# Eight adaLN products moved from the layer-0 output projection into the raw-weight stage ahead of it

**Trace summary.** The page is one execution under the profiler, slowest core; times in us unless marked ns, Lnnn a source line. Parts: engine busy times, 40 slices in busy tenths (PEclk is TensorE's granted clock), DMA queues, the critical chain, the costliest instruction groups (busy, mean ns, idle before and its releaser), DMA issues.

```text
span 2393.2 us, 35560 instructions
## 1 busy us (share of the span) xinstructions
PE 2307.1 (96%) x12570; PEld 1969.7 (82%) x12570; DVE 1778.7 (74%) x2217; ACT 952.0 (40%) x1101; POOL 204.3 (9%) x177
## 2 busy tenths in 40 slices
PE   5999999899999999999899999998999999999998
PEld 3668887788888888888778888787888888888887
DVE  6755779988878887788986666598887566665667
ACT  2011353444333433344455545434433344433443
POOL 0000004300000000000521101151000000000014
PEclk9999999999999999999999999999999999999999
DMA  9998669577777777777766666476776555555554
GB/s 374 422 396 314 271 246 342 222 302 282 274 274 291 278 290 276 275 287 281 276 244 246 237 250 243 167 296 233 278 290 224 186 193 190 182 189 193 188 198 158
DMA packets 86616, 619.79 MB, mean 259 GB/s; under 512 B 10264, under 2 KB 10520, under 8 KB 11544
## 3 DMA queue, kind: packets, MB, share of 16 engines
q1 hardware_dynamic: 85680, 617.79, 68.2%
q10 hardware_dynamic: 872, 1.15, 0.1%
HBM read 616.80 MB, written 2.10 MB: 259 GB/s over the span
## 4 chain that ended last, share of the span: by engine, by line
PE 85%; DVE 8%; DMA 4%; issue 2%; ACT 1%; SPq 0%; DVEq 0%; POOL 0%; POOLq 0%; ACTq 0%
PE ps L1116 45%; PE ps L1114 11%; PE ps L1119 11%; PE ps L1066 7%; DMA adaw<-ada_dram 4%; PE ps L1053 3%; DVE wlow L667 3%; DVE adaw L675 3%; PE ps L1030 1%; PE ps L1032 1%; PE ps L1077 1%; ACT whigh L489 1%; DVE work L705 0%; PE ps L1083 0%; PE ps L1261 0%
## 5 line engine op out<-in xcount | busy, mean ns | idle before, releaser
L489 ACT ACTIVATE whigh<-raw 128x1024 fp32r<-128x1024 f32 x704 | 744.6, 1060 | 1099.8 <-PE ps L1116 1059.7
L667 DVE TENSOR_TENSOR wlow<-raw,whigh 128x1024 fp32r<-128x1024 f32 x704 | 878.9, 1266 | 365.7 <-ACT whigh L489 357.3
L1116 PE MATMUL ps<-hn,whigh 128*128 128x512 f32 x3232 | 1018.2, 396 | 0.4 <-DVE wlow L667 0.3
L1116 PE MATMUL ps<-mid,whigh 128*128 128x512 f32 x1856 | 588.0, 396 | 10.9 <-DVE wlow L667 10.9
L1116 PEld LDWEIGHTS ps<-hn,whigh 128*128 128x128 f32 x3232 | 493.2, 189 | 1.1 <-issue 1.0
L1114 PE MATMUL ps<-hn,wlow 128*128 128x256 f32 x1616 | 449.8, 278 | 0.0
L1119 PE MATMUL ps<-hn,wlow 128*128 128x256 f32 x1616 | 448.1, 277 | 0.0
L675 DVE CUSTOM_DVE_ANT_0 adaw<-adaw,cact 128x2048 f32<-128x2048 f32 x156 | 360.4, 2311 | 24.0 <-DMA adaw<-ada_dram 23.6
L1114 PEld LDWEIGHTS ps<-hn,wlow 128*128 128x128 f32 x1616 | 303.3, 188 | 73.9
L1119 PEld LDWEIGHTS ps<-hn,wlow 128*128 128x128 f32 x1616 | 303.8, 188 | 69.2
L1116 PEld LDWEIGHTS ps<-mid,whigh 128*128 128x128 f32 x1856 | 284.6, 189 | 15.6 <-issue 9.8
(11 more groups left out here) (213 smaller groups left out, 1478.7 us busy)
## 6 DMA issues: line engine op xcount, KB each, us to landing
raw<-wts_dram SPq DMA_DIRECT2D x386, 1024.0 KB, 4.8
adaw<-ada_dram SPq DMA_DIRECT2D x156, 1024.0 KB, 6.7
adaw_more<-ada_dram SPq DMA_DIRECT2D x20, 1024.0 KB, 9.4
raw<-ada_dram SPq DMA_DIRECT2D x16, 1024.0 KB, 12.5
work<-wts_dram SPq DMA_DIRECT2D x6, 1024.0 KB, 11.2
x<-xT_dram SPq DMA_DIRECT2D x4, 512.0 KB, 11.6
out_dram<-x SPq DMA_DIRECT2D x4, 512.0 KB, 2.7
cact<-c_row_dram SPq DMA_DIRECT2D x1, 1024.0 KB, 4.9
```

The source lines that it names most:

```text
L489: act.activation(whigh[:, (2 * s + h) % 4, :], raw[:, s, h * HALF:(h + 1) * HALF], ACT.Copy)\
L667: dve.tensor_tensor(wlow[:, half, :], raw[:, s, h * HALF:(h + 1) * HALF], whigh[:, half, :].bitcast(F32), ALU.subtract).then_inc(S["low_re ...
L1116: ins = pe.matmul(ps[:, s, :], whigh[:, half, w], src[:, kk, :, :], start=kk == 0, stop=kk == kts - 1, skip_group_check=True)
```

**Starting point.**

| what | value |
|---|---|
| time, median of 3 runs | 2394.79 us (2394.68 to 2396.49) |
| time of the profiled execution | 2395.07 us |
| its span in the profile | 2393.2 us |
| mean granted TensorE clock | 0.992 of full speed |
| TensorE (PE) busy | 2307.1 us, 96% |
| VectorE (DVE) busy | 1778.7 us, 74% |
| ScalarE (ACT) busy | 952.0 us, 40% |
| GpSimd (POOL) busy | 204.3 us, 9% |
| DMA | 619.79 MB, mean 259 GB/s |
| chain that ended last | PE 85%, DVE 8%, DMA 4%, issue 2% |

**Task.**

```python
def reference(...):
    c_act = jax.nn.silu(c)
    for layer in range(DEPTH):                                   # DEPTH = 2, D_MODEL = 2048
        j = layer // 2
        shift, scale, gate = jnp.split(c_act @ ada_w[layer, 0] + ada_b[layer, 0], 3, axis=-1)
        hn = rmsnorm(x, norm_g[layer, 0]) * (1.0 + scale[:, None, :]) + shift[:, None, :]
        if layer % 2 == 0:
            y = rglru_mlstm_mixer(hn, ab_w_in[j], ab_w_out[j], ...)   # ends in mix @ w_out
        else:
            y = stick_breaking_mixer(hn, sb_w_qkv[j], sb_w_out[j])
        x = x + gate[:, None, :] * y
        shift, scale, gate = jnp.split(c_act @ ada_w[layer, 1] + ada_b[layer, 1], 3, axis=-1)
        hn = rmsnorm(x, norm_g[layer, 1]) * (1.0 + scale[:, None, :]) + shift[:, None, :]
        x = x + gate[:, None, :] * swiglu(hn, ffn_w1[layer], ffn_w3[layer], ffn_w2[layer])
    return rmsnorm(x, final_g)
```

**Patch.** The raw-weight stage takes 42 units instead of 34, and the bodies of `out0` take 2, 2, 2 and 0 instead of 4, 4, 4 and 2. The order and the number of all units, 192, stay. The added units fall to slots 0, 2, 5, 10, 17, 19, 22 and 23 of the stage. All six buffers take turns for the first 36 units of the stage instead of the first 30; the units after them use the two buffers of adaw. The last four are loaded in slots 21 and 22, each when the unit two before it is done; before, the last two were loaded together in slot 21. ScalarE's wait before the first splits moves likewise, from 30 units of the stage done to 36.

```diff
--- before.py
+++ after.py
@@ -69,7 +69,7 @@
 STORED = {"q": (0, 0, 0, 8, float(DH) ** -0.5), "k": (4, 0, 4, 8, 1.0)}
 FULL = ("o", "x_branch", "y_branch")
 
-FULL_UNITS = (1, 2, 1, 2, 2, 2, 1, 2, 1, 2, 1, 2, 1, 1, 1, 1, 1, 1, 2, 1, 2, 2, 1, 1)
+FULL_UNITS = (2, 2, 2, 2, 2, 3, 1, 2, 1, 2, 2, 2, 1, 1, 1, 1, 1, 2, 2, 2, 2, 2, 2, 2)
 FULL_PE = {0: [("gate_sums", None)], 1: [("gate_rows", None)], 3: [("head", 0)], 5: [("head", 1)], 7: [("head", 2)], 9: [("head", 3)],
            11: [("head", 4)], 12: [("lru", 0)], 13: [("head_roots", None)], 14: [("lru", 1)], 15: [("mlstm_out", None)],
            16: [("lru", 2)], 18: [("lru", 3)]}
@@ -87,7 +87,8 @@
             20: [("lru_end", 3), ("lru_out", 2), ("lru_out", 3)], 21: [("lru_out", 4)], 22: [("lru_out", 5)],
             23: [("lru_out", 6)], 24: [("lru_out", 7)]}
 FULL_RING = 6
-FULL_LOADS = 7
+FULL_RINGED = 36
+FULL_LOADS = 9
 
 
 def run_stream(eng, body, between):
@@ -135,10 +136,10 @@
     between("prologue", None)
     for j in range(6):
         body(IN0 + j, FULL[j // 2], 0, j % 2, 0, 0)
-    body(OUT0, "out0", 0, 0, 33, 4, True)
-    body(OUT0 + 1, "out0", 0, 1, 35, 4)
-    body(OUT0 + 2, "out0", 0, 2, 37, 4)
-    body(OUT0 + 3, "out0", 0, 3, 39, 2)
+    body(OUT0, "out0", 0, 0, 37, 2, True)
+    body(OUT0 + 1, "out0", 0, 1, 38, 2)
+    body(OUT0 + 2, "out0", 0, 2, 39, 2)
+    body(OUT0 + 3, "out0", 0, 3, 40, 0)
     between("norm", 1)
     ffn(FFN0, 0)
     between("norm", 2)
@@ -312,9 +313,10 @@
         def full_place(u):
 
             k = u - EARLY
-            slot = k % FULL_RING if k < 5 * FULL_RING + 2 else k % 2
+            slot = k % FULL_RING if k < FULL_RINGED else k % 2
             if slot < 2:
-                return adaw[:, slot, :], ada_loaded[slot], EARLY_LOADS + (k // FULL_RING if k < 5 * FULL_RING + 2 else FULL_LOADS - 1)
+                return adaw[:, slot, :], ada_loaded[slot], EARLY_LOADS + (k // FULL_RING if k < FULL_RINGED
+                                                                          else FULL_RINGED // FULL_RING + (k - FULL_RINGED) // 2)
             return adaw_more[:, slot - 2, :], more_loaded[slot - 2], k // FULL_RING
 
         def start_place(k):
@@ -343,7 +345,7 @@
 
                 place, loaded, _ = full_place(u)
                 k = u - EARLY
-                if k < 2 or k >= 5 * FULL_RING + 2:
+                if k < 2 or k >= FULL_RINGED + 2:
                     sp.wait_ge(S["unit_done"], u - 2 + 3)
                 elif k >= FULL_RING:
                     sp.wait_ge(S["unit_done"], u - FULL_RING + 3)
@@ -356,11 +358,10 @@
                     sp.dma_start(raw[:, s, :], wts[n * CH + s + CH + KT, :, :]).then_inc(weight_loaded[s], 16)
                     for u in full_units(n * CH + s):
                         ahead = u + FULL_RING
-                        if ahead < EARLY + 5 * FULL_RING + 2:
+                        if ahead < EARLY + FULL_RINGED + 2:
                             load_unit(ahead)
-                    if n * CH + s == 21:
-                        for u in range(EARLY + 5 * FULL_RING + 2, EARLY + sum(FULL_UNITS)):
-                            load_unit(u)
+                        elif u >= EARLY + FULL_RINGED and u + 2 < EARLY + sum(FULL_UNITS):
+                            load_unit(u + 2)
 
             def body(n, kind, q, i, pair, units, fresh=False, inner={}):
                 if kind in FULL:
@@ -483,7 +484,7 @@
                 for h in range(2):
 
                     if isinstance(n, int) and n == OUT0 and s < 2:
-                        act.wait_ge(S["unit_done"], EARLY + 5 * FULL_RING + 2)
+                        act.wait_ge(S["unit_done"], EARLY + FULL_RINGED + 2)
                     else:
                         act.wait_ge(S["halves_multiplied"], n * 8 + 2 * s + h + 1)
                     act.activation(whigh[:, (2 * s + h) % 4, :], raw[:, s, h * HALF:(h + 1) * HALF], ACT.Copy)\
```

**Forecast.** The prediction took DVE as the limit in layer 0's output projection. Its terms, -9.1 - 2 + 1.5 = -9.6, rounded to -9.5 us, gave 2385.3 us, range 2381.5 to 2390.5.

**After the run.** The edit hardly moved the run time (-0.46%).

The changed kernel took 2383.85 us (median of 6 runs, 2383.57 to 2385.42) against 2394.49 us (median of 6 runs) before: 10.6 us less, a ratio of 0.9954 with a 95% interval of 0.9944 to 0.9964. The profiled execution took 2383.70 us, its span is 2381.6 us against 2393.2.

A forecast was written before the change was run, and what follows sets the result against it.

The forecast's parts named there:

- The pace of the projection: Output projection of layer 0: with 6 products left it reaches layer 1's pace, 76.4 instead of 85.5 us, -9.1 us.
- The norm behind the projection: Between the last splits and the norm's reciprocal: a moved product of 2.69 us no longer stands there, counted as -2 us.
- The start of the projection: Last four products of the raw-weight stage, loaded one by one, push the projection's second split and last RG-LRU tiles: +1.5 us.
- The raw-weight stage takes the 18 us of DVE work for nothing: Raw-weight stage: eight added products, 18 us of DVE work, nearly all vanish in DVE's idle time and the loads' lead.
- The strongest way to slower: Raw-weight stage: 8.4 MB moved forward saturate DMA, all 21.4 us of raw weights reach TensorE's path, 2405 us; chance of slower 0.05.

**Why the prediction was right, and which of its steps was mis-sized.**

The changed kernel took 2383.85 us where 2385.3 us was forecast (range 2381.5 to 2390.5), 10.6 us less than before instead of 9.5. The main cause is shown: VectorE's (DVE's) time in the output projection of layer 0 had set TensorE's pace there. With only eight DVE products put back into that projection, without any load, the kernel took 2396.69 us, which is the time before (ratio 1.0005, 0.9995 to 1.0015). With the old order and all its loads kept, but eight of the products cut to 128 of 2048 columns, it took 2383.87 us (ratio 0.9955), the whole gain, while DMA moved 373 GB/s in the projection against 316 before. So the eight loads moved along with the work had no measurable part in the gain.

**The pace of the projection, forecast -9.1 us: right.** It was taken from the sister stage, the same projection in layer 1 with 8 instead of 14 products, which took 76.4 us from the first residual update to the last product against 85.5 us in layer 0. The changed kernel took 76.13 us (-9.4). Over 75 us of the stage TensorE went from 68.28 to 75.00 us busy and DVE from 74.26 to 66.73.

**The norm behind the projection, forecast -2 us: mis-sized, -3.94 us.** From the end of TensorE's last product to the first one of the FFN it took 10.31 us before and 6.37 us after. The forecast took a part of the single 2.69 us product that stands in front of the norm's reciprocal. But two chains ended there almost together: the product on DVE, at about 458.2 us, and the squares on GpSimd, late because DVE was late with the last updates of x, which were through ScalarE's root at 457.4 us. With the product in the way but the updates in time (two units kept in the last body) the stretch took 9.50 us; with no product in the way but the updates late (four products put back, the last of them ahead of those updates) 8.47 us; with neither 6.37. Of the last, 0.51 us is TensorE's clock, as four small products of the norm took 0.71 us there and 1.22 in the other three; without it the stretch is 6.88 us. So updates in time alone save 0.8 us, no product in the way alone 1.8, and both together 3.4, more than the 2.7 that the two add up to. These are single profiled executions. A rule that I tried behind the forecast, that the product is worth only the 1.06 us by which the wait for the reciprocal shrank (1.70 to 0.64), failed for the same reason: with the updates in time, the product in the way made the stretch 2.6 us longer (9.50 against 6.88).

**The start of the projection, forecast +1.5 us: the mechanism right, the size near, +0.94 us, with 0.21 us more to the first update.** The product squeezed in ahead of the second split pushed it: TensorE waited 1.22 us for the first product instead of 0.27. From the start of the raw-weight stage to that product it took 208.67 us against 207.73; four kernels whose stage held 42 units show 208.59 to 208.76 (the changed one among them), and the kernel with the old stage of 34 units and eight short products in the projection 207.83. With the 0.21 us the two come to 1.15; the 1.5 us of the forecast had no working behind them.

**The raw-weight stage takes the 18 us of DVE work for nothing: right.** TensorE stayed busy 50.00 of 50.00 us in each window from 150 to 350 us, in both kernels, with DMA at 421 and 308 GB/s in the first two against 392 and 276 before. The strongest way to slower, weights held up by the 8.4 MB moved forward, did not come: TensorE did not wait although DMA was full in the first window (share 1.01).

**Not in the forecast: 0.95 us won ahead of the stage and 1.52 us lost behind the FFN's first product.** The first is not the change's: the kernel with the old stage, the old order of loads and the eight short products began the stage at 143.85 us, the kernels with products put back or taken in another order at 143.74 to 145.29. The second can be placed. The first residual update of FFN 0 is still level, at 652.03 in the kernel before and 638.97 after, both 190.3 us behind the FFN's first product; at the first update of the output projection of layer 1, 1553.47 and 1541.83, 1.5 us are lost. Between them TensorE's clock differs in two places. Both kernels wait 2.75 us for DVE's `mid`, but only the changed one has the low clock behind the wait, and 0.8 us is lost by the update behind it (1187.29 and 1174.96). At the norm in front of layer 1 the changed kernel has the low clock for longer, and the rest is lost there. A row of the timeline and a window of each, before, then after:

```profile
1142.86 0.39 PE L1114 MATMUL ps<-mid,wlow 128*128 128x256 f32 x1 [2.75 <-DVE mid L774]
...
1214.00:1226.00 12.00, 9.08 (x39) 7.74 (x40) 11.01 (x28) 6.38 (x15) 0.51 (x1) 0.72 0.47 180
```

```profile
1129.80 0.58 PE L1115 MATMUL ps<-mid,wlow 128*128 128x256 f32 x1 [2.75 <-DVE mid L775]
...
1200.00:1212.00 12.00, 8.10 (x29) 6.93 (x30) 10.23 (x23) 6.36 (x13) 1.78 (x2) 0.57 0.61 242
```

The third number from the end of a window is the mean granted clock: 0.57 against 0.72 over 12 us at the norm. In the 6 us around the wait (1128 to 1134 after, 1141 to 1147 before) it is 0.72 against 1.00. Why the clock fell at the same wait in one kernel and not in the other, no run shows.

By the spans the terms come to -11.6 us where their sum in the forecast was -9.6: the norm was 1.9 us too small, the pace 0.3 too small and the start 0.35 too dear, and the two stretches that stood in no term (-0.95 and +1.52) took 0.6 us back. By the medians it is 10.6 against 9.5, as the profiled execution before was 0.6 us above its median and the one after 0.15 below. That the time came within 1.5 us of the forecast is in part luck.

**What to carry to other kernels.**

Work that is free in one stage can be the limit in the next; look for the stage where DVE is at 99% and TensorE waits, and for one with room before it, and take the gain from a sister stage that already runs at the lower load. Where a wait ends, look at every chain that ends within a few microseconds of it: the last wait in the trace prices one chain as if the others stood still. Here removing both saved 3.4 us, where the two single gains add up to 2.7. And work out a stage with the lag with which an engine enters it. Here DVE paid back 4.4 us of lag with two products in each body; with three, its body took 22.83 us against TensorE's 22.4, and the lag stayed to the end.

**What the runs showed of the hardware.**

**TensorE's clock at a norm.** The granted clock fell from 2.4 to 1.2 GHz (1.00 to 0.50) in TensorE's idle time at the norm and came back after it. Windows of 4 us around the norm behind the projection, before and then after; the columns are us, busy time of PE, PEld, DVE, ACT and POOL, granted clock, DMA share and GB/s:

```profile
452.00:456.00 4.00, 0.61 (x4) 0.52 (x4) 3.96 (x5) 2.01 (x3) 3.56 (x3) 0.92 0.65 252
456.00:460.00 4.00, 2.20 (x8) 1.85 (x8) 2.62 (x5) 0.26 (x1) 0.05 (x1) 0.50 0.82 297
460.00:464.00 4.00, 2.28 (x8) 1.99 (x8) 3.75 (x10) 2.31 (x5) 0.00 (x0) 0.50 0.54 227
464.00:468.00 4.00, 4.00 (x20) 3.41 (x19) 4.00 (x11) 2.60 (x6) 0.00 (x0) 0.80 0.00 0
```

```profile
442.00:446.00 4.00, 1.20 (x10) 0.99 (x8) 3.67 (x6) 2.80 (x4) 1.52 (x1) 1.00 0.26 109
446.00:450.00 4.00, 2.08 (x8) 1.72 (x9) 3.01 (x10) 1.71 (x4) 0.00 (x0) 0.61 0.75 256
450.00:454.00 4.00, 4.00 (x15) 3.42 (x14) 4.00 (x12) 2.60 (x6) 0.00 (x0) 0.53 0.64 268
454.00:458.00 4.00, 4.00 (x24) 3.50 (x24) 4.00 (x11) 2.62 (x6) 0.00 (x0) 1.00 0.00 0
```

With the shorter wait the small products of the norm still ran at the full clock (the four of L1154 took 0.71 us instead of 1.22), but the first products of the FFN then ran at the half clock (15 in 4 us, against 24 in the next 4 us). In the kernel with the old order and eight products cut to 128 columns these four took 1.22 us and the last sums of squares 1.01 instead of 0.61, and the stretch from TensorE's last product to the FFN 7.49 us instead of 6.37. So about 0.9 us at such a norm depends on where the clock falls. The changed kernel's FFN then began with more of the half clock than the one before (0.53 in the window from 450, 0.80 in the one from 464), but its first residual update came 190.3 us behind its first product in both, so this difference cost nothing that lasted. The Trainium skill ("TensorE: Matmul & The Clock Gate", section "What's actually happening") says that the low clock is the default and that activity releases it; the rows agree, as the clock falls in TensorE's idle time and is back at 1.00 (454 to 458 us, after) once the FFN keeps the engine busy.

**DVE beside GpSimd.** In the projection of the changed kernel a pair of low-half subtractions took 3.31 us at 372.86, where GpSimd was at work on the squares, and 2.35 us at 383.96, where GpSimd ended its work at 384.02. At 350.21, with GpSimd idle, such a pair took 2.36 us.

```profile
372.86 3.31 DVE L668 TENSOR_TENSOR wlow<-raw,whigh 128x1024 fp32r<-128x1024 f32 x2
...
383.96 2.35 DVE L668 TENSOR_TENSOR wlow<-raw,whigh 128x1024 fp32r<-128x1024 f32 x2
```

```profile
373.48 1.60 POOL L454 TENSOR_TENSOR work<-work 128x256 f32<-128x256 f32 x1
...
381.35 2.67 POOL L454 TENSOR_TENSOR work<-work 128x256 f32<-128x256 f32 x1
```

The Trainium skill ("SBUF — State Buffer", section "Who interferes with whom") says that a DVE instruction with two SBUF inputs contends with a GpSimd instruction that reads SBUF. The rows agree. It bears on this case, as part of the DVE time that bound the projection may be such waiting; how much was not tried.
